# Differential attention with the two softmaxes of a head combined before the product with the values

## The diff under test

The two maps of a head are one step (a pair). VectorE takes both maxima in one reduction over two PSUM banks, forms the ratio `-lambda * sum0 / sum1`, and adds the second map's exponentials times this ratio to the first's. The combined rows are turned once and multiplied by the values once; VectorE scales the product by `1 / sum0`. A conditioning product follows every second pair, as it followed every fourth unit, and goes to bank O1.

```diff
+            def scores(n):
+                t, h = todo[n]
+                banks = [use(bank, k.pair_probs_ready, l, t, h) for bank in PAIR_BANKS[n % 2]]
+                for j in range(2):
+                    rows = slice(64 * j, 64 * j + 64)
+                    mm = nc.tensor.matmul(banks[j][:, 0:keys], k.qt[rows, h, P * t:P * t + P], k.kt[rows, h, 0:keys],
+                                          start=True, stop=True)
...
+            scores(0)
+            for n in range(len(todo) + 1):
+                if n + 1 < len(todo):
+                    scores(n + 1)
+                if n >= 1:
+                    values(n - 1)
+                if n < len(todo):
+                    turn(n)
+                if n in conditioning_steps(l):
+                    conditioning(*conditioning_steps(l)[n])
...
+            def pair_exp(n):
...
+                for j in range(2):
+                    at = 2 * (n % 2) + j
+                    ins = activate(k.pair_probs[:, at, 0:keys], k.banks[PAIR_BANKS[n % 2][j]][:, 0:keys], ACT.Exp,
+                                   bias=k.nmax[:, at:at + 1], scale=k.q_rstd[:, t, 2 * h + j:2 * h + j + 1],
+                                   accum_out=k.psums[:, at:at + 1])
...
+                for n in range(len(pairs) + 1):
+                    if n < len(pairs):
+                        pair_exp(n)
+                    if n >= 1:
+                        pair_turned(n - 1)
+                    if n in conditioning_steps(l):
+                        conditioning_rows(*conditioning_steps(l)[n])
...
+            def pair_max(n):
...
+                then(v.tensor_reduce(nmax, k.psum[:, first:first + 2, 0:keys], X_AXIS, ALU.max, negate=True))
+                v.tensor_tensor(nmax, nmax, k.q_rstd[:, t, 2 * h:2 * h + 2], ALU.mult)\
...
+            def pair_mix(n):
...
+                then(v.reciprocal(rs, k.psums[:, at:at + 2]))
+                then(v.scalar_tensor_tensor(out=k.pair_ratio, in0=rs[:, 1:2], scalar=k.neg_lam, in1=k.psums[:, at:at + 1],
+                                            op0=ALU.mult, op1=ALU.mult))
+                v.scalar_tensor_tensor(out=k.pair_probs[:, at, 0:keys], in0=k.pair_probs[:, at + 1, 0:keys], scalar=k.pair_ratio,
+                                       in1=k.pair_probs[:, at, 0:keys], op0=ALU.mult, op1=ALU.add)\
...
+            def pair_out(n):
...
+                v.tensor_scalar(k.o[:, t, P * h:P * h + P], k.bank_of["pv", "diff", l, t, h][:, 0:P], k.pair_rsum[:, n % 2, 0:1],
+                                None, ALU.mult).then_inc(k.pair_out.sem, k.pair_out.step(l, t, h))
...
+                pair_max(0)
+                for n in range(len(pairs) + 1):
+                    if n + 1 < len(pairs):
+                        pair_max(n + 1)
+                    if n >= 1:
+                        pair_out(n - 1)
+                    if n < len(pairs):
+                        pair_mix(n)
```

More of the change, by code:

```diff
@@ L197, in conditioning_steps, with head_pairs @@
     todo = [(l + 1, n) for n in range(4)] if l + 1 < LAYERS else []
-    return {4 * i + 3: step for i, step in enumerate(todo + [(l, 4), (l, 5)])}
+    return {2 * i + 1: step for i, step in enumerate(todo + [(l, 4), (l, 5)])}
+def head_pairs(l):
+    return [(t, h) for t in tiles_of(l, "q") for h in range(UNITS // 2)]
 def attention_units(l):
@@ L326, in load_program @@
         if key[0] == "out" and key[2:] == (0, "s0"):
-            sp.wait_ge(k.pv_done.sem, k.pv_done.at("diff", key[1], 3, UNITS - 1))
+            sp.wait_ge(k.pv_done.sem, k.pv_done.at("diff", key[1], 3, UNITS // 2 - 1))
             load_gate_bias(key[1])
@@ L342, in load_program @@
     sp.wait_ge(k.stored, 16)
+PAIR_BANKS = [("S0", "S1"), ("G0", "G1")]
 def tensor_program(pe, k):
@@ L520, in conditioning @@
         wt = weights(("ada", l, n), KT_D, 512)
-        bank = k.bank_of["ada", l, n] = (split_bank if l == 0 and n < 4 else gemm_bank)(k.ada_rows_ready, l, n)
+        if l == 0 and n < 4:
+            bank = split_bank(k.ada_rows_ready, l, n)
+        else:
+            bank = use("O1", k.ada_rows_ready, l, n)
+        k.bank_of["ada", l, n] = bank
         for c in range(2):
@@ L911, in attention, with paired_attention, turn, values @@
                     values(n - 1)
[L912 to L916, removed]
+        def paired_attention():
+            todo = head_pairs(l)
+            def scores(n):
+                t, h = todo[n]
+                keys = 512 if t >= 2 else TOK
+                banks = [use(bank, k.pair_probs_ready, l, t, h) for bank in PAIR_BANKS[n % 2]]
[3 more added lines that the diff above has]
+                                          start=True, stop=True)
+                mm.then_inc(k.scores_done.sem, k.scores_done.step("diff", l, t, h))
+            def turn(n):
+                t, h = todo[n]
+                wait(k.pair_mixed, l, t, h)
+                transposes(("p", "diff", l, t, h), [k.pair_probs[:, 2 * (n % 2), P * c:P * c + P] for c in range(4 if t >= 2 else 2)],
+                           (k.probs_turned, "diff", l, t, h))
+            def values(n):
+                t, h = todo[n]
+                wait(k.probs_turned, "diff", l, t, h)
+                bank = k.bank_of["pv", "diff", l, t, h] = use("O0", k.pair_out, l, t, h)
+                last = 3 if t >= 2 else 1
+                for c in range(last + 1):
+                    mm = nc.tensor.matmul(bank[:, 0:P], k.pair_probs_t[:, n % 2, P * c:P * c + P], k.v[:, c, P * h:P * h + P],
+                                          start=(c == 0), stop=(c == last))
+                mm.then_inc(k.pv_done.sem, k.pv_done.step("diff", l, t, h))
+            scores(0)
[8 more added lines that the diff above has]
+                    conditioning(*conditioning_steps(l)[n])
+                if n - 1 in conditioning_steps(l) and conditioning_steps(l)[n - 1][0] > l:
+                    turn_conditioning(*conditioning_steps(l)[n - 1])
@@ L973, in tensor_program @@
                 wait(k.heads_turned, branch, l, "q", 3, 0)
-            attention(branch)
+            if branch == "diff":
+                paired_attention()
+            else:
+                attention(branch)
             def turn_branch():
@@ L1417, in out_squares @@
             def out_squares(t):
-                wait(k.unit_out, "diff", l, t, UNITS - 1)
+                wait(k.pair_out, l, t, UNITS // 2 - 1)
                 for h in range(4):
@@ L1432, in turned_probs @@
                     .then_inc(k.probs_turned.sem, k.probs_turned.step(branch, l, t, u))
[L1434 to L1442, removed]
@@ L1443, in scalar_program @@
-            if branch == "diff":
-                out_squares(3)
-            wait(k.scores_done, branch, l, 3, UNITS - 1)
+            pairs = head_pairs(l)
+            def pair_exp(n):
+                t, h = pairs[n]
+                keys = 512 if t >= 2 else TOK
+                wait(k.max_ready, "diff", l, t, h)
+                if n >= 2:
+                    wait(k.turned, "p", "diff", l, *pairs[n - 2])
+                for j in range(2):
[3 more added lines that the diff above has]
+                                   accum_out=k.psums[:, at:at + 1])
+                ins.then_inc(k.pair_probs_ready.sem, k.pair_probs_ready.step(l, t, h))
@@ new lines, in pair_turned @@
+            def pair_turned(n):
+                t, h = pairs[n]
+                keys = 512 if t >= 2 else TOK
+                wait(k.turned, "p", "diff", l, t, h)
+                if n >= 2:
+                    wait(k.pv_done, "diff", l, *pairs[n - 2])
+                activate(k.pair_probs_t[:, n % 2, 0:keys], k.bank_of["p", "diff", l, t, h][:, 0:keys], ACT.Copy)\
+                    .then_inc(k.probs_turned.sem, k.probs_turned.step("diff", l, t, h))
+            if branch == "diff":
+                for n in range(len(pairs) + 1):
[5 more added lines that the diff above has]
+                        conditioning_rows(*conditioning_steps(l)[n])
+                    if 5 <= n < len(pairs) and pairs[n - 2][1] == UNITS // 2 - 1:
+                        out_squares(pairs[n - 2][0])
+                out_squares(3)
+                wait(k.scores_done, "diff", l, 3, UNITS // 2 - 1)
+            else:
+                for n in range(len(todo) + 1):
+                    if n < len(todo):
+                        exp(n)
+                    if n >= 1:
+                        turned_probs(n - 1)
+                wait(k.scores_done, branch, l, 3, UNITS - 1)
@@ L2179, in unit_out @@
                 wait(k.pv_done, branch, l, t, u)
-                side = 0 if branch == "diff" else u % 2
+                side = u % 2
                 bank = k.bank_of["pv", branch, l, t, u][:, vd * side:vd * side + vd]
@@ L2183, in unit_out @@
                 then(v.reciprocal(rs, k.psums[:, n % 4:n % 4 + 1]))
[L2184 to L2192, removed]
@@ L2193, in unit_out @@
-                ins.then_inc(k.unit_out.sem, k.unit_out.step(branch, l, t, u))
-                wait(k.unit_out, branch, l, t, u)
```

(58 more changed lines are left out.)

## What the kernel has to compute

```python
def diff_attend(q, k, v, lam, scale):
    s = jnp.einsum('bqhmd,bkhmd->bhmqk', q, k).astype(jnp.float32) * scale
    p = jax.nn.softmax(s, axis=-1)
    a = (p[:, :, 0] - lam * p[:, :, 1]).astype(v.dtype)
    return jnp.einsum('bhqk,bkhv->bqhv', a, v)
```

## Where the time went without the edit

| what | before |
|---|---|
| time, median of three | 1844.1 us |
| profiled execution, its own time | 1845.52 us |
| its span | 1843.7 us |
| TensorE busy over the span | 1686.4 us (91%) |
| VectorE busy over the span | 838.0 us (45%) |
| ScalarE busy over the span | 608.3 us (33%) |
| chain of waits, share on TensorE / VectorE / ScalarE | 79% / 10% / 4% |
| differential attention, layer 0 | 1141.6 to 1220.8 us: TensorE busy 66.42, VectorE 47.80, ScalarE 43.85 of 79.20, granted clock 0.98 |
| differential attention, layer 1 | 1729.7 to 1771.7 us: TensorE busy 37.57, VectorE 23.62, ScalarE 24.93 of 42.00, granted clock 0.96 |

### One profiled run, no edit

The page is one execution under the profiler, slowest core; times in us unless marked ns, Lnnn a source line. Parts: engine busy times, 40 slices in busy tenths (PEclk is TensorE's granted clock), DMA queues, the critical chain, the costliest instruction groups (busy, mean ns, idle before and its releaser), DMA issues.

```text
span 1843.7 us, 22259 instructions
## 1 busy us (share of the span) xinstructions
PE 1686.4 (91%) x8706; PEld 1251.6 (68%) x8706; DVE 838.0 (45%) x1523; ACT 608.3 (33%) x1023; POOL 504.5 (27%) x288
## 2 busy tenths in 40 slices
PE   7899987899998999999999999899989997999897
PEld 6785876434344776787667887578767784688676
DVE  6564643222213736403465242564576605454453
ACT  3421441000001325311564133551233522543452
POOL 0220000000003441013630344222334334625534
PEclk9999997899999999999999999999999998899999
DMA  6662545599995240022102224611325031142522
GB/s 248 232 218 91 173 158 230 208 394 411 395 411 208 92 137 2 24 61 94 69 1 69 69 92 162 227 69 46 124 75 180 32 114 51 69 137 92 205 82 91
DMA packets 90658, 269.21 MB, mean 146 GB/s; under 512 B 5568, under 2 KB 9920, under 8 KB 83904
## 3 DMA queue, kind: packets, MB, share of 16 engines
q1 hardware_dynamic: 90560, 267.85, 39.8%
HBM read 266.79 MB, written 1.05 MB: 145 GB/s over the span
## 4 chain that ended last, share of the span: by engine, by line
PE 79%; DVE 10%; ACT 4%; issue 3%; POOL 2%; DMA 1%; POOLq 0%; DVEq 0%; SPq 0%; ACTq 0%
PE bank L389 11%; PE bank L391 11%; PE bank L390 11%; PE bank L745 6%; PE bank L497 6%; PE bank L894 5%; PE bank L474 3%; PE bank L765 3%; PE bank L430 2%; PE bank L431 2%; PE bank L432 2%; PE bank L988 2%; PE bank L990 2%; PE bank L989 2%; PE bank L720 2%
## 5 line engine op out<-in xcount | busy, mean ns | idle before, releaser
L389 PE MATMUL bank<-split_ring,h_hi 128*128 128x512 f32 (+2 forms) x896 | 346.9, 387 | 13.3 <-DVE h_lo L1549 5.1
L391 PE MATMUL bank<-split_ring,h_lo 128*128 128x512 f32 (+2 forms) x896 | 343.3, 383 | 0.0
L390 PE MATMUL bank<-split_ring,h_hi 128*128 128x512 f32 (+2 forms) x896 | 343.3, 383 | 0.0
L2357 POOL TENSOR_TENSOR split_ring<-weights_qt_kt,split_ring 128x2048 fp32r<-128x2048 f32 (+2 forms) x38 | 163.6, 4307 | 471.4 <-ACT split_ring L1034 451.0
L1034 ACT ACTIVATE split_ring<-weights_qt_kt 128x2048 fp32r<-128x2048 f32 (+2 forms) x86 | 159.5, 1857 | 175.3 <-DMA weights_qt_kt<-in_w_in 102.4
L389 PEld LDWEIGHTS bank<-split_ring,h_hi 128*128 128x128 f32 x896 | 170.2, 190 | 46.9 <-DVE h_lo L1549 6.0
L390 PEld LDWEIGHTS bank<-split_ring,h_hi 128*128 128x128 f32 x896 | 170.5, 190 | 31.3 <-issue 0.5
L391 PEld LDWEIGHTS bank<-split_ring,h_lo 128*128 128x128 f32 x896 | 170.2, 190 | 31.8
L2324 POOL TENSOR_TENSOR small<-small 128x1 f32<-128x1 f32 (+3 forms) x53 | 55.4, 1045 | 349.7 <-DVE small L1514 167.4
L497 PEld LDWEIGHTS bank<-const,probs 128*128 128x128 f32 x608 | 69.3, 147 | 110.3 <-ACT probs L1034 76.0
L497 PE MATMUL bank<-const,probs 128*128 128x128 f32 x608 | 104.9, 294 | 42.2 <-ACT probs L1034 22.4
(11 more groups left out here) (303 smaller groups left out, 2880.9 us busy)
## 6 DMA issues: line engine op xcount, KB each, us to landing
weights_qt_kt<-in_w_in SPq DMA_DIRECT2D x72, 1024.0 KB, 5.2
weights_qt_kt<-in_w_up_flat SPq DMA_DIRECT2D x16, 2048.0 KB, 11.6
weights_qt_kt<-in_w_down_flat SPq DMA_DIRECT2D x16, 2048.0 KB, 11.4
weights_qt_kt<-in_w_gate_flat SPq DMA_DIRECT2D x16, 2048.0 KB, 8.5
weights_qt_kt<-in_w_ada SPq DMA_DIRECT2D x12, 2048.0 KB, 8.0
weights_qt_kt<-in_w_br SPq DMA_DIRECT2D x12, 1024.0 KB, 7.5
weights_qt_kt<-in_w_kv SPq DMA_DIRECT2D x8, 1024.0 KB, 5.1
weights_qt_kt<-in_w_out SPq DMA_DIRECT2D x8, 1024.0 KB, 5.1
```

The source lines that it names most:

```text
L389: nc.tensor.matmul(out, h_hi, w_hi[:, c, :], start=(kt == 0), stop=False)
L390: nc.tensor.matmul(out, h_hi, w_lo[:, c, :], start=False, stop=False)
L391: mm = nc.tensor.matmul(out, h_lo, w_hi[:, c, :], start=False, stop=(kt == KT_D - 1))
L2357: g.tensor_tensor(k.split_ring[:, slot, 0:n], k.pool6[:, slot * SLOT:slot * SLOT + n], k.split_ring[:, slot, HALF:HALF + n].bitcast(F32), ...
```

## Timing with the edit

The edit cost 4.0% of the run time.

| what | before | after |
|---|---|---|
| time, median | 1843.6 us (four runs, with the one taken beside the change) | 1917.45 us (four runs, 1915.09 to 1919.08) |
| ratio after / before | | 1.0400, interval 1.0382 to 1.0418 |
| span of the profiled execution | 1843.7 us | 1917.3 us |
| differential attention, layer 0 | 79.2 us, granted clock 0.98 | 126.06 us, 0.66 |
| differential attention, layer 1 | 42.0 us, 0.96 | 70.02 us, 0.65 |

The account below looks back on a forecast made before the run. TensorE was taken to bound both differential stages before, a ring of engines after. Losses of 6.4 us (512-key pairs), 6.4 (256-key pairs), 5 (conditioning) and 4 (clock) sum to +22 us: 1866 us, between 1848 and 1884.

Parts of the forecast that it names:

- TensorE bounds the stages before, and will not after: Both differential stages: TensorE's share of a 512-key pair falls to 2.9 us, busy 55 to 60% instead of 84 to 89%.
- One 512-key pair will last 4.8 us instead of 4.41: Differential stages: engines linked in a ring make sixteen 512-key pairs lose 0.4 us each, 6.4 us.
- terms for ring and conditioning: Differential stages: 6.4 us for sixteen 512-key pairs, 6.4 us for eight 256-key pairs, 5 us for eight conditioning products.
- Each conditioning product costs 0.6 us more than before: Eight conditioning products: copies, exponentials, values and combination follow one another, roughly 0.6 us more each, 5 us.
- The lower clock costs 4 us: Differential stages: TensorE, less busy, may be granted the lower clock more often; 4 us allowed.
- The stretched VectorE instructions: VectorE in the pairs: combination put at about 0.69 us like a 512-column pass; no term for stretching.
- The way to the other side: Differential stages: maxima taken while TensorE turns, saving about 19 us, 1825 us; chance of faster by over 0.2% 0.12.

## Review

### Why the prediction was right in its direction and wrong in its size

**The main cause.** The changed kernel runs the engines in a ring: TensorE issues the scores of pair n+1 only behind the turning of pair n-1, VectorE takes their maximum ahead of combining pair n, and the turning of pair n waits for that. Only the order of the same instructions was changed (scores two pairs ahead and ahead of the turning, combination ahead of output and maximum, conditioning rows copied one pair later), and the kernel fell from 1917.45 to 1846.75 us, beside 1843.8 us for the kernel before. The ring cost 25 us by its length, and 48 us through what it exposed: the lower clock and stretched VectorE instructions. With both of these taken away (extra products in TensorE's waits, one input from SBUF for VectorE's instructions) and the ring left, the kernel took 1868.98 us.

**"TensorE bounds the stages before, and will not after": right.** It was busy for 84 and 89% of the two stages before, at a granted clock of 0.98 and 0.96, and had half the turnings and value products to save. None of that saving reached the end, since TensorE then waited for VectorE ahead of every turning, 1.4 us at the least.

**"One 512-key pair will last 4.8 us instead of 4.41": right for the full clock.** The forecast added up turning, scores, maximum, output, ratio and combination. At nearly the full clock and without stretches a pair lasted 5.03 us, of which 0.22 belong to the longer one-input forms of that trial: 4.81. The terms were near one by one: the reduction of 1024 columns was estimated at 1.23 us and took 1.22, the combination at 0.69 and took 0.75. The turning was entered with 0.55 us, where the row of before has 0.66; it stood 0.59 us ahead of the next scores. With 256 keys the forecast expected two pairs and their conditioning product to take 2.2 us more than before; without clock and stretches they took 10.6 us against 8.7, 1.9 more. The forecast's terms for ring and conditioning came to 18 us; measured with clock and stretches away are 25, about 20 without the longer forms.

**"Each conditioning product costs 0.6 us more than before": of the right size.** In layer 1, with clock and stretches out of the way, two 512-key pairs with such a product lasted 13.15 us, 1.2 more than two plain pairs (5.03 each) and the product (1.85). In the kernel before it was 11.03 us, 0.4 more than two plain pairs (4.41 each) and the product, so one costs about 0.9 us more than before. Around the last product of layer 0 the same reckoning gives 1.3 us against 1.2, only 0.1 more. Copying its rows one pair later gave 5.6 us for the eight.

**"The lower clock costs 4 us": this step failed, by far.** The forecast had seen that TensorE would be busy for little over half of the stages; it then allowed 4 us with no row behind it. The kernel before has two short stretches that could have priced it, with a granted clock of 0.73 (1168.5 to 1174.8 us) and 0.66 (1729.7 to 1734.7 us). The granted clock of the changed kernel's stages was 0.66 and 0.65, and plain pairs ran at the level of 1.2 GHz for the most part. The turning and the scores both lie in the ring, and took 1.12 us and 2.08 us instead of 0.66 and 1.13. The product with the values, which the forecast had left out of the ring, took 2.07 us instead of the 1.16 at the full clock and held the output up by 0.51 us: 6.8 us a pair instead of about 5. Extra products in TensorE's idle time, whose results nothing reads, raised the clock to 0.89 and 0.80 and made the kernel 18 us faster. With the stretches already gone they made it 34 us faster (1903.22 to 1868.98 us), at a clock of 0.95 and 0.92. So the term was 18 to 34 us and not 4. The Trainium skill's page "TensorE: Matmul & The Clock Gate", section "A second HAM failure mode: psum-queue depth-cycling", tells of a kernel where short idle times between groups of matmuls make the clock swing between its two levels; this trace agrees, with idle times of 1.4 us and more ahead of the turnings and two durations of the same scores, 1.13 and 2.08 us.

**The stretched VectorE instructions: a term put at nothing, and this failed too.** The forecast took the combination for a pass over 512 columns, 0.69 us. Beside a GpSimd instruction it took 5.07 us, and instructions on one or two columns took up to 4.08 us, until GpSimd's ended; about 23 us of such excess lay in the two stages. With the second map's exponentials left in PSUM and the small products made by instructions with one input from SBUF, no such duration was left, GpSimd's work being the same, and the kernel took 14 us less in spite of one instruction more a pair, and 31 us less where the extra products had already raised the clock (1899.64 to 1868.98 us). The Trainium skill's page "SBUF — State Buffer", section "Who interferes with whom", says that a VectorE instruction with two inputs from SBUF contends with a GpSimd instruction that reads SBUF, and its section "SBUF: two separate sides" that whichever starts first holds the port pair to its end; the trace agrees with the first, 4.08 us for one column that takes 0.22 us alone, and with the second where GpSimd's start is clearly the earlier one (0.43 us there). The two combinations of 5.07 us have recorded starts 0.03 and 0.04 us ahead of GpSimd's and waited all the same, so starts as close as this do not tell who goes first. The warning was in the trace of the kernel before as well:

```profile
1196.34 4.54 POOL L2471 TENSOR_TENSOR split_ring<-weights_qt_kt,split_ring 128x2048 fp32r<-128x2048 f32 x1
...
1198.45 0.35 DVE L2188 SCALAR_TENSOR_TENSOR o<-bank,small,o 128x128 f32<-128x128 f32 x1
1198.84 2.97 DVE L2202 SCALAR_TENSOR_TENSOR o<-o,out_rstd,aux 128x128 f32<-128x128 f32 x4
...
1219.57 1.14 DVE L2202 SCALAR_TENSOR_TENSOR o<-o,out_rstd,aux 128x128 f32<-128x128 f32 x4
```

The gating of the outputs (L2202), two inputs from SBUF, took 2.97 us for four instructions while GpSimd subtracted, against 1.14 us undisturbed. The accumulation of the outputs (L2188), one input from PSUM, took 349 to 352 ns in all of its 24 instances, one of them inside that subtraction.

**The stretches and the clock do not add up as separate terms.** Taken out alone they gave 14 and 18 us, together 48. A VectorE instruction that stands still for 4 us stops a ring, and TensorE with it (idle for 6.83 us ahead of one turning). That this lowers the clock for what follows fits the clocks of 0.89 and 0.80 with the stretches and 0.95 and 0.92 without them, but was not taken apart.

**The way to the other side** was put at 1825 us, for a kernel whose pairs overlap so well that a 512-key pair lasts about VectorE's own 3.3 us. With the other order it lasted 3.50 us where nothing met GpSimd; stretches of over 4 us and a clock of 0.86 and 0.72 remained, and the whole took 1846.75 us. What each of them costs in that order was not measured.

### What to carry to other kernels

When a change halves one engine's work, write down the order in which each engine will now issue, and follow one item round all of them: if every step waits for the one before, the saved work only becomes idle time, and issuing the next item's first product ahead of the wait is what brings it back. If TensorE will be idle for much of a stage (here about 40% of it), price its instructions in the loop at the durations that the same trace shows at the lower clock. Before giving VectorE an instruction with two inputs from SBUF in a waiting loop, look for what GpSimd runs there; here one of the inputs could stay in PSUM.

### What the runs showed of the hardware that was not expected

- How long a blocked VectorE instruction takes is set by GpSimd's instruction and hardly by its own size: one column took 0.22 us alone and 4.08 us beside a GpSimd subtraction of 2048 columns, to that one's end; 512 columns took 0.75 us and 5.07 us, to 0.55 us behind it. The subtraction's own duration did not change (4.49 to 4.50 us in the stages after, 4.52 to 4.54 before).
- Useless products made the kernel faster: 112 extra matrix products in two stages, 18 us less in all, as they raised the granted clock from 0.66 to 0.89 in layer 0.
- Short idle times were enough for the lower clock: the changed kernel's scores took 1.13 us at 1234.75 us and 2.08 us at 1241.09, with pauses of 1.66 and 1.69 us between them, and plain pairs whose matmuls paused for 0.7 to 1.8 us at a time stayed at a granted clock of 0.50 (1255.51 to 1267.51 us). Over the stage it was 0.66, where the kernel before had 0.98.
